# A two-layer encoder trunk on eight cores: first rows turned by TensorE, another order of W_in, and the gate/up casts of layer 1 moved into layer 0's feed-forward

### What is the reference?

```python
for l in range(DEPTH):                                   # 2
    h = rmsnorm(x, norm_mix_pre[l])
    p = h @ w_in[l]                                      # 1024 x 2080
    fp, qp, kp, vp, gp, af, ab = jnp.split(p, IN_OFFSETS, axis=-1)
    y_f = fourier_mix(fp)                                # real part of a 2-D DFT
    y_g = gla_bidirectional(h, qp, kp, vp, gp, af, ab, ...)  # chunked gated linear attention
    m = jnp.concatenate([y_f, y_g], axis=-1) @ w_out[l]
    x = x + rmsnorm(m, norm_mix_post[l])
    h2 = rmsnorm(x, norm_ffn_pre[l])
    f = (jax.nn.silu(h2 @ w_ffn_gate[l]) * (h2 @ w_ffn_up[l])) @ w_ffn_down[l]  # 1024 -> 2816 -> 1024
    x = x + rmsnorm(f, norm_ffn_post[l])
```

### What does the change do?

Three things. The first tile of layer 0 is no longer turned by four DMA transposes: TensorE transposes `hb0` into four banks of PSUM, and VectorE (j = 0, 2) and ScalarE (j = 1, 3) copy them into `a_hTv[0]`. W_in's q and k block is loaded first as before, the z block as soon as the second x tile is in, and the other blocks after the four `power_a`. The gate and up weights get one scratch tensor for each layer: layer 0's casts are spread over tiles 1 to 7 and the DFT stage, and layer 1's are issued in layer 0's second phase, two in each group; in group 0 GpSimd waits for the last block of W_down (`s_wd`) before them, ahead of that group's `power_o`.

```diff
--- before.py
+++ after.py
@@ -25,8 +25,6 @@
 
 WBLK = [(0, 512), (512, 1024), (1024, 1536), (1536, 2048), (2048, 2080)]
 NP = NF // 2
-
-GU_CAST = [[(i // 2, i % 2) for i in range(16) if t == min(i // 2, 6 - (15 - i) // 3)] for t in range(8)]
 
 
 
@@ -126,7 +124,7 @@
     a_d = scratch("a_d", [8, 128, 512], BF16)
 
     yt_d = scratch("yt_d", [4, 128, S], BF16)
-    gu_d = scratch("gu_d", [NP, 128, 2, 8, 256], BF16)
+    gu_d = [scratch(n, [NP, 128, 2, 8, 256], BF16) for n in ("gu0_d", "gu1_d")]
 
     arena = nc.alloc_sbuf_tensor("arena", [128, ARENA_COLS], F32)
     psum = nc.alloc_psum_tensor("psum", [128, 4096], F32)
@@ -297,6 +295,7 @@
     s_yb0 = sig("pool_yb_zero")
     s_tr = sig("pe_tr")
     s_hT = dma_sigs("x_turned", 4)
+    s_tr0, s_h0d, s_h0a = sig("pe_first_turned"), sig("dve_first_hT"), sig("act_first_hT")
     s_ht, s_hTe = dma_sigs("h_turned", 4), sig("dve_hT")
     s_psA = sig("pe_proj")
     s_pA_act = sig("act_proj_out")
@@ -398,6 +397,10 @@
 
         return pos(dr, ch // 2) * 2 + pos(dr, ch)
 
+    def first_turned(j):
+
+        return bank[4 + j].bitcast(BF16).rearrange("p (c t) -> p c t", c=8)
+
     def os_of(ch):
 
         return g_os[ch % 2] if ch >= 4 else bf_g[ch % 2]
@@ -609,8 +612,17 @@
         for l in range(DEPTH):
 
             for t in range(8):
-                for j in range(4):
-                    w.wait_ge(s_hT[j], l, t)
+                if l == 0 and t == 0:
+                    for j in range(4):
+                        w.wait_ge(s_hb, 0, "a", j)
+                        for c in range(8):
+                            i = e.transpose(out=bank[4 + j].bitcast(BF16)[:, c * 128:(c + 1) * 128], in_=hb0[j][:, c * 128:(c + 1) * 128], identity=identb)
+                        i.then_inc(*s_tr0(j))
+                    w.wait_ge(s_h0d, 2)
+                    w.wait_ge(s_h0a, 3)
+                else:
+                    for j in range(4):
+                        w.wait_ge(s_hT[j], l, t)
                 if t == 1:
                     w.wait_ge(s_const, 7)
                 for k in range(17):
@@ -871,6 +883,9 @@
 
         for j in range(4):
             sq_a(0, 0, j)
+        for j in (1, 3):
+            w.wait_ge(s_tr0, j)
+            e.copy(out=a_hTv[0][:, :, tok(j)], in_=first_turned(j)).then_inc(*s_h0a(j))
         e.dma_start(out=sgn, in_=c_sgn).then_inc(*s_const("sgn"))
         e.dma_start(out=alt, in_=c_alt).then_inc(*s_const("alt"))
         e.dma_start(out=amul, in_=c_amul).then_inc(*s_const("amul"))
@@ -1171,6 +1186,9 @@
 
         for j in range(4):
             norm_a(0, 0, j)
+            if j % 2:
+                w.wait_ge(s_tr0, j - 1)
+                e.tensor_copy(out=a_hTv[0][:, :, tok(j - 1)], in_=first_turned(j - 1)).then_inc(*s_h0d(j - 1))
         for l in range(DEPTH):
 
             def evict(t, k):
@@ -1414,14 +1432,11 @@
                 i = e.memset((fw_at, bw_at)[dr].qe[b], 0.0)
             i.then_inc(*s_q0(l, dr))
 
-        def load_w_in(l):
+        def load_w_in(l, blocks=range(5)):
             if l > 0:
                 w.wait_ge(s_up, l - 1, 8 * NF - 1)
-
-            for n, bi in enumerate((1, 0, 2, 3, 4) if l == 0 else range(5)):
+            for bi in blocks:
                 lo, hi = WBLK[bi]
-                if l == 0 and n == 1:
-                    w.wait_ge(s_x[3], 0, 0)
                 e.dma_start(out=w_in_of(bi), in_=w_in[l, :, lo:hi].rearrange("(c p) n -> p c n", p=128)).then_inc(*s_w[bi](l))
 
         def power_a(l, t, j):
@@ -1432,9 +1447,17 @@
             w.wait_ge(s_ms, l, tl)
             e.tensor_tensor(out=col, in0=col, in1=mhalf, op=ALU.pow).then_inc(*s_arms(l, tl))
 
-        load_w_in(0)
+        def cast_gu(l, c):
+
+            for n, src in enumerate((w_gate, w_up)):
+                e.dma_start(out=gu_d[l][:, :, n, c, :].rearrange("f p n -> p f n"), in_=src[l, c * 128:(c + 1) * 128, :].rearrange("p (f n) -> p f n", f=NP)).then_inc(*s_gc(l, c, n))
+
+        load_w_in(0, (1,))
+        w.wait_ge(s_x[1], 0, 0)
+        load_w_in(0, (0,))
         for j in range(4):
             power_a(0, 0, j)
+        load_w_in(0, (2, 3, 4))
         for l in range(DEPTH):
 
             e.memset(y0n, 0.0).then_inc(*s_yb0(l))
@@ -1465,8 +1488,8 @@
                     w.wait_ge(s_of, l, 0, t * 4 - 1)
                     e.dma_start(out=of_d[t - 1].rearrange("p (j n) -> p j n", j=4), in_=ofst).then_inc(*s_oof(l, t - 1))
 
-                for c, n in GU_CAST[t]:
-                    e.dma_start(out=gu_d[:, :, n, c, :].rearrange("f p n -> p f n"), in_=(w_gate, w_up)[n][l, c * 128:(c + 1) * 128, :].rearrange("p (f n) -> p f n", f=NP)).then_inc(*s_gc(l, c, n))
+                if l == 0 and t > 0:
+                    cast_gu(0, t - 1)
 
             load_walpha(l, 1)
             e.dma_start(out=fw, in_=c_fw).then_inc(*s_fw(l))
@@ -1476,6 +1499,8 @@
             w.wait_ge(s_psB, l, 3)
             e.dma_start(out=woutv, in_=w_out[l].rearrange("(c p) n -> p c n", p=128)).then_inc(*s_wo(l))
             scale_k(l, 0, 15)
+            if l == 0:
+                cast_gu(0, 7)
             for k in range(TAIL):
                 if k >= TURN:
                     for u in due(AT17, "cum", k - TURN, 0):
@@ -1488,7 +1513,6 @@
             w.wait_ge(s_oa, l, 6)
             w.wait_ge(s_osg, l, 6)
             w.wait_ge(s_oof, l, 6)
-            w.wait_ge(s_gc, l, 7, 1)
             phase_end(e, w, "pool", l, "B")
 
             zero_q(l, 1)
@@ -1519,6 +1543,12 @@
                     e.dma_start(out=ytg, in_=yt_d[:, :, (6 - g) * 512:(7 - g) * 512].rearrange("c p s -> p c s")).then_inc(*s_ytg(l, g + 1))
                     for j in range(3):
                         load_x(g + 1, j)
+                if l + 1 < DEPTH:
+
+                    if g == 0:
+                        w.wait_ge(s_wd, l, NF - 1)
+                    cast_gu(l + 1, g)
+                if nxt:
                     for ch in range(g * 4 + 4, g * 4 + 8):
                         power_o(l, ch)
                 ahead = not nxt and l + 1 < DEPTH
@@ -1558,7 +1588,6 @@
         for j in range(4):
             e.dma_start(out=xs[j], in_=x_in[tok(j), :]).then_inc(*s_x[j](0, 0))
         e.dma_start(out=mz, in_=c_mz).then_inc(*s_mz(0))
-        turn_x(0, 0)
         for dr in range(2):
             e.dma_start(out=tri[dr], in_=c_tri[dr]).then_inc(*s_cG(dr))
         for l in range(DEPTH):
@@ -1567,7 +1596,7 @@
             def load_x(t):
                 for j in range(4):
                     tl = t * 4 + j
-                    if t >= 2:
+                    if t >= 2 or l == 0:
                         w.wait_ge(s_hb, l, "a", tl - 4)
                     e.dma_start(out=a_xt[j], in_=x_src[tok(tl), :]).then_inc(*s_x[j](l, t))
 
@@ -1651,7 +1680,7 @@
                     load_sg(g * 4 + 2 + n // 2)
                 if pr >= 3:
                     w.wait_ge(s_up, l, (pr - 3) * 2 + 1)
-                e.dma_start(out=guv[pr % 3], in_=gu_d[pr % NP]).then_inc(*s_gu[pr % 3](l, pr))
+                e.dma_start(out=guv[pr % 3], in_=gu_d[l][pr % NP]).then_inc(*s_gu[pr % 3](l, pr))
                 if n == 2 and g > 0:
 
                     for j in range(4):
```

### Where does the old version spend its time?

How to read it: one execution, slowest core, us unless ns; L and a number is a source line. 1 busy time by engine, 2 the same in 40 slices (tenths; PEclk the granted TensorE clock), 3 DMA queues, 4 the chain that set the end, 5 groups by cost and what they waited for, 6 DMA issues and landing times.

```text
span 3025.0 us, 44074 instructions; the slowest of 8 cores (2984.1 to 3025.0 us)
## 1 busy us (share of the span) xinstructions
PE 2819.7 (93%) x14714; PEld 1344.0 (44%) x15004; DVE 1497.6 (50%) x2540; ACT 1013.5 (34%) x1928; POOL 441.9 (15%) x674
## 2 busy tenths in 40 slices
PE   3999877999999999999999998699999999999997
PEld 1444433444444444444444444344444444444443
DVE  1567754454454545444135777545454544545421
ACT  1555433323232322323135545313233231323321
POOL 2333212010100101010023321210010101001000
PEclk9999988999999999999999999799999999999999
DMA  8999847653544434342479995494343435434331
GB/s 149 189 193 190 151 114 201 183 177 110 186 124 156 157 128 167 117 174 92 131 171 211 200 179 141 143 255 148 129 167 113 177 111 190 139 138 145 127 124 40
DMA packets 301020, 464.12 MB, mean 153 GB/s; under 512 B 144448, under 2 KB 229440, under 8 KB 277248
## 3 DMA queue, kind: packets, MB, share of 16 engines
q1 hardware_dynamic: 202848, 305.54, 33.5%
q0 software_dynamic: 95008, 155.21, 22.8%
q10 hardware_dynamic: 2944, 0.54, 0.2%
HBM read 403.03 MB, written 96.21 MB: 165 GB/s over the span
## 4 chain that ended last, share of the span: by engine, by line
PE 84%; DMA 6%; DVE 4%; SPq 3%; issue 2%; POOL 1%; ACT 0%; DVEq 0%; ACTq 0%; POOLq 0%; PEldq 0%
PE psum L719 20%; PE psum L743 20%; PE psum L750 20%; PE psum L700 7%; PE psum L474 7%; PE psum L471 4%; SPq L1555 2%; DMA arena<-c_dft 2%; DMA arena<-x 1%; DMA arena<-arena 1%; DMA arena<-gu_d 1%; PE psum L655 1%; PE psum L546 1%; PE psum L576 1%; PE psum L654 1%
## 5 line engine op out<-in xcount | busy, mean ns | idle before, releaser
L743 PE MATMUL psum<-arena 128*128 128x512 bf16 x2754 | 659.9, 380 | 9.1 <-DVE arena L1312 4.4
L750 PE MATMUL psum<-arena 128*128 128x512 bf16 x2744 | 658.1, 380 | 3.8
L719 PE MATMUL psum<-arena 128*128 128x512 bf16 x2762 | 611.8, 379 | 5.1 <-DVE arena L1338 2.2
L1338 DVE TENSOR_TENSOR arena<-psum,arena 128x512 bf16<-128x512 f32 x352 | 243.5, 692 | 733.3 <-PE psum L750 731.9
L975 ACT ACTIVATE arena<-psum 128x512 bf16<-128x512 f32 x352 | 210.1, 597 | 984.3 <-PE psum L743 984.1
L750 PEld LDWEIGHTS psum<-arena 128*128 128x128 bf16 x2816 | 276.0, 98 | 333.8 <-issue 2.7
L719 PEld LDWEIGHTS psum<-arena 128*128 128x128 bf16 x2816 | 274.7, 98 | 329.4 <-issue 3.2
L743 PEld LDWEIGHTS psum<-arena 128*128 128x128 bf16 x2816 | 269.4, 98 | 299.2 <-issue 9.6
L474 PE MATMUL psum<-arena 128*128 128x512 bf16 x1490 | 350.3, 381 | 4.2 <-ACT arena L870 0.9
L1030 DVE SCALAR_TENSOR_TENSOR arena<-psum,arena 128x1024 f32<-128x1024 f32 x128 | 164.3, 1284 | 377.0 <-ACT arena L799 313.6
L700 PE MATMUL psum<-arena 128*128 128x512 bf16 x1000 | 233.9, 390 | 14.4 <-DVE arena L1030 11.2
(11 more groups left out here) (140 smaller groups left out, 2600.4 us busy)
## 6 DMA issues: line engine op xcount, KB each, us to landing
arena<-gu_d SPq DMA_DIRECT2D x176, 1024.0 KB, 4.9
arena<-x SPq DMA_DIRECT2D x32, 512.0 KB, 9.0
arena<-x POOLq DMA_DIRECT2D x32, 512.0 KB, 12.4
xb_d<-arena POOLq DMA_DIRECT2D x32, 512.0 KB, 3.2
arena<-xb_d POOLq DMA_DIRECT2D x32, 512.0 KB, 10.3
y<-arena POOLq DMA_DIRECT2D x32, 512.0 KB, 3.1
arena<-xb_d SPq DMA_DIRECT2D x28, 512.0 KB, 7.1
arena<-c_dft SPq DMA_DIRECT2D x12, 1024.0 KB, 14.6
```

The lines of the kernel that those rows point to most:

```text
L719: i = e.matmul(bank[b0 + hf], lhsT=uTv[:, f, j * 128:(j + 1) * 128], rhs=wdv[:, f, hf * 512:(hf + 1) * 512], start=f == 0, stop=f == NF - 1)
L743: i = e.matmul(pg, lhsT=wv[:, 0, c, fs], rhs=e_hTv[:, c, :], start=c == 0, stop=c == 7)
L750: i = e.matmul(pu, lhsT=wv[:, 1, c, fs], rhs=e_hTv[:, c, :], start=c == 0, stop=c == 7)
L1338: e.tensor_tensor(out=uTv[:, f, :], in0=bank[1 + (f % 2) * 2], in1=r_sg[f % 2], op=ALU.mult).then_inc(*s_u(l, n))
```

### How long did it take before?

| What | Value |
| --- | --- |
| Time, median of 3 runs | 3018.31 us (3014.01 to 3038.49) |
| Profiled execution, time and span of its slowest core | 3026.55 us, 3025.0 us |
| TensorE busy | 2819.7 us (93%) |
| VectorE, ScalarE, GpSimd busy | 1497.6, 1013.5, 441.9 us |
| Chain that ended last | PE 84%, DMA 6%, DVE 4%, SPq 3% |
| Landing of `gla_out_norm` loads, from issue, median | 18.2 us |
| DMA share, 500 to 520, 520 to 540, 540 to 560 us | 1.02, 1.04, 1.02 |
| TensorE's waits for DMA from 1500 to 2110 us (layer 1's first phase) | 5.2 us for turned rows, 0.9 us for `c_dft`, 0.3 us for `gu_d` |

### What was expected?

The prediction took TensorE (busy 93% of the span) to bound the kernel and summed 3018 - 15 (start) + 25 (W_down wait) - 4 (layer 1) = 3024 us. It predicted 3023 us, 2999 to 3044 in 8 of 10 cases.

### What happened to the run time?

The kernel now needs 0.87% more time.

The changed kernel is slower: a median of 3050.12 us (10 runs) beside 3020.61 us for the kernel before in the same sessions (10 runs). The ratio is 1.0087, 95% interval [1.0069, 1.0105], which is about 26 us.

The account below looks back on a forecast made before the run.

Parts of the forecast that it names:

- The forecast of this wait: Layer 0's feed-forward, group 0: GpSimd holds chunk 4's power for W_down, TensorE stands from about 525 to 550 us; 25 us lost.
- the missing traffic: Layer 0's feed-forward: no gate and up loads compete while TensorE stands, so W_down may land by 545 us, not near 550.
- the gain of the start: Layer 0's first tile: q and k begin some 25 us earlier, but constants land at about 45 us; 15 us taken off.
- Freeing its first phase of casts: Layer 1's first phase: without casts, TensorE's wait for DMA, only 6 us before, shrinks; 4 us taken off.

### Why the time rose, and why the forecast was too low

**The main cause: GpSimd's list, not the casts.** Ahead of the moved casts the change makes GpSimd wait for the last W_down load in group 0 of layer 0's feed-forward. The next thing on its list is the power for chunk 4, which VectorE's gate and then TensorE's `turn_y` need. GpSimd stands 45.6 us on the profiled core, TensorE 24.3 to 29.9 us over the cores. With that wait alone put into the kernel before, the ratio was 1.0090 [1.0058, 1.0121]; with it alone taken out of the changed kernel it was 0.9978 [0.9955, 1.0000], while the changed kernel had 1.0087. Group 0 takes 165.8 to 168.6 us in the four kernels with the wait and 139.1 to 141.3 us in the four without it. The means are 167.7 and 139.8 us: 28 us.

**The clock adds little.** On the profiled core TensorE ran at a granted clock of 0.50 (1.2 GHz) for the first 5 us behind the wait: the first eight matmuls took 3.62 us, the next eight 2.37 us, and eight took 1.89 us later. This is about 2 us of the 28. The Trainium skill's "TensorE: Matmul & The Clock Gate" (Part 1: The HAM clock gate) describes a gate with two levels, 1.2 and 2.4 GHz, that falls when TensorE idles; the trace agrees here, with 0.50 granted from 546 to 551 us behind 27 us without matmuls. The start of the kernel before does not show such a fall: its granted clock is recorded as 1.00 throughout, with no matmul before 49.68 us.

**The forecast of this wait held.** It said that TensorE would stand from about 525 to 550 us and lose 25 us, because the gate and up loads stop meanwhile and W_down lands sooner. In the changed kernel TensorE stood from 519.4 to 546.8 us on a core that was some 5 us earlier. The direction of the result, slower, came from this term. One part of the size was luck: the forecast read the last W_down load of the kernel before as landing near 550 us, but it was issued at 498.1 us and landed 59.5 us later, at 557.6 us. It then took off 5 us for the missing traffic, where the landing shortened by 11.4 us (48.1 us behind the issue); the two misses nearly cancel.

**The step that failed: the gain of the start.** The forecast took off 15 us, with the constants landing at about 45 us and the fold's copies at 46 us. On the profiled core the constants landed at 50.6 us and the copies began at 51.6 us, 9.8 us earlier than before; the fold ended 7.7 us earlier (mean of the cores), half of the term. The forecast took the last issue as 7 us later than the 20.66 us of before, because of ScalarE's two copies, and gave it the median landing of 18.2 us. The first of these issues did come 6.6 us later, but the last came 9.7 us later, at 30.34 us, because the issues between took longer, and it landed some 20 us behind that. The two copies were the wrong quantity to go by. With the constants issued ahead of the copies, the first at 16.45 us and so nearly as early as in the kernel before (15.58 us), the last was still issued only at 28.16 us, the constants landed at 50.1 us and the fold ended at 60.5 us. ScalarE's issue of the two 0.5 KB loads took 5.93 and 8.04 us there, beside 1.39 and 7.71 us in the kernel before. What holds the issue and the landing up stays open: the earlier W_in block and the earlier loads of the next rows are likely, since they are what the change put there, but no run took them away. A smaller part went to the clock: while TensorE waited for the fold's copies its granted clock fell to 0.50, and 28 matmuls of the fold took 7.80 us where 31 had taken 6.85 us. The Trainium skill's "DMA: Bandwidth & Descriptors" (Issuing engines are not separate DMA queues) says that DMAs of ScalarE, SyncE and GpSimd run on the same 16 DMA engines and interleave whoever issues them; the trace agrees as far as the last constant, issued 2.2 us sooner on ScalarE's queue, landed only 0.5 us sooner, with the DMA engines' share at 1.01 or more from 10 to 50 us.

**And it was not carried on.** The forecast took the gain at the fold as a gain of the whole. From the fold to layer 0's second phase the three kernels with the new start and layer 0's casts at their old tiles took 366.9, 372.0 and 376.3 us, and the two with the old start 365.9 and 369.2 us. The second phase then began at 433.9 us instead of 437.3 us (means of the three and of the two): about 3 us are left of 15, with a spread of 5 us to either side between executions, so that no gain at all is not excluded. TensorE's wait for the turned rows of later tiles is one place where it went. In these three kernels it is 4.3, 8.4 and 10.4 us (mean of the cores) and in the two with the old start 5.0 and 5.9 us, and the stretch is the longer the longer this wait, but for the two shortest; in the changed kernel it is 11.1 us. On the profiled cores TensorE was ready for tile 3 (counted from 0) at 150.0 us, where it had been ready at 165.1 us, but its turned rows came at 163.8 us, where they had come at 171.3 us: these rows are loaded, normed and turned in a chain of their own, and TensorE, being earlier, waits longer for it.

**The term that was missing: layer 0's late casts.** The forecast costed the moved casts in layer 1 and in the feed-forward, but not the spreading in layer 0. The last tile's pair is now issued just ahead of the load of the backward decay weights, from 345.8 us on (the decay weights' loads begin at 348.6 us), by the same engine. The small load of `b_alpha_bwd` behind them landed 31.3 us after its issue instead of 7.3 us, and TensorE waited 10.7 us on the profiled core, 7.7 us in the mean. All three kernels with the late casts show this wait (7.7, 8.3 and 8.5 us), none of the others does. Their second phase begins at 438.4 to 440.2 us, beside 433.9 us with the casts at their old tiles: 5 us. Putting the old tiles back alone lowered the ratio from 1.0087 [1.0069, 1.0105] to 1.0048 [1.0025, 1.0070]; the two intervals just touch, so that the wait is shown and its price is rough.

**Layer 1 held.** Freeing its first phase of casts was forecast to win 4 us. That phase takes 361.4 us in the five kernels without its casts and 365.6 us in the three with them: 4.2 us. TensorE's waits for DMA in it, 4.0 us before as the mean of the cores, are gone on every core of the changed kernel. The casts cost 1.7 us in groups 1 to 7 (965.8 beside 964.1 us, the same kernels), which was not forecast.

The sum by stretches: -3 (start) +5 (late casts) +28 (wait) +2 (casts in the groups) -4 (layer 1) = +28 us, beside a measured 26 us. The forecast had -15 +25 -4 = +6. The gap is the start's 12 us and the late casts' 5 us, with 3 us more of the wait and the 2 us of the casts in the groups. What stays open: how much of the start's gain survives on average, since two of the kernels with it have only two comparable timings each, and what holds the constants' loads up.

### What carries over to other kernels?

An engine's list is a queue too: before a wait is put ahead of cheap work such as issuing a copy, look at what stands behind it on that list and who needs it; here a wait that no data needed held back a computation of 1 us behind it and cost 28 us. Placing the same casts without the wait cost nothing in that group, so a precaution against traffic should be tried before it is paid for. A gain at the very start is only a gain if the next chain is early as well. A small load that something waits for is better not issued just behind big ones: here it landed 24 us later, though no run put it ahead of them in the changed kernel.

### What did the runs show that was not expected?

Issuing a small load is not always cheap: at the start, with the DMA engines' share at 1.01 or more from 10 to 50 us, ScalarE's two issues of a 0.5 KB load took 1.39 and 7.71 us in the kernel before, 4.40 and 6.56 us in the changed one and 5.93 and 8.04 us with the constants issued ahead of the copies. ScalarE did nothing else meanwhile: in the last of these kernels its two copies, next on its list, began at 36.29 us, when the last issue had ended (36.20 us). And 22 W_down loads took until 541 us to land, 48.1 us after the last was issued, although TensorE stood from 519.4 us on and no gate or up load was issued between the one at 519.4 us, which landed 10.2 us later, and the landing: before, with these loads going on, the last one had taken 59.5 us.
